# Output projection and routing of a two-layer mixture-of-experts backbone made one stage

## The chip, the cores and the metric

The kernel runs on one core of a Trainium2 chip. The metric is the time on the device, in microseconds (us); less is better. Five engines work beside each other: TensorE (PE in the profile; its weight loads are PEld), VectorE (DVE), ScalarE (ACT), GpSimd (POOL) and SyncE (SP, which here issues most of the transfers). Each runs its own list of instructions in order, and they wait for one another by semaphores.

## The reference

Two layers over 768 tokens (256 of context, 512 latent) of width 1024. Each layer mixes tokens in three ways (attention, a recurrence, a neighbourhood attention), joins the results through `w_out`, and then sends them through 16 experts, each of which chooses its own tokens. The part that the change touches:

```python
y_l = jnp.concatenate([oa_l, ob[:, n_ctx:], on_l], axis=-1) @ w_out[i]
x_l = x_l + m_l[2] * rms_norm(y_l, g_post_mix[i])
if need_ctx:                      # i < DEPTH - 1; the same for the context rows
    ...
h_l = modulate(rms_norm(x_l, g_pre_ffn[i]), m_l[3], m_l[4])   # h * (1 + scale) + shift
# ec_moe, for latent and context tokens apart:
aff = jax.nn.softmax((h @ w_router).astype(jnp.float32), axis=-1)
gate, idx = lax.top_k(aff.swapaxes(1, 2), cap)
```

The factors `m` come from a product of a conditioning vector with `w_mod` (1024 x 6144 per layer) plus a bias `b_mod`. The last layer's context rows are not part of the output.

## The kernel before

A layer is a sequence of blocks: first projection, attention, the recurrence (gates, chunks, readout), `mix_out`, `routing`, `experts`, `ffn_out`. All engines meet at the end of a block; a group of blocks ends besides with a clearing of its semaphores.

**`mix_out`** (L1684 to L1854) multiplies tiles of 128 tokens by `w_out`, four in the last layer, six otherwise. Weights and inputs are split into a high and a low half (`mo_w_hi`, `mo_w_lo`, `mo_mix_hi`, `mo_mix_lo`), so that a tile takes 48 matmuls 128x512 (L1736). The first two tiles are interleaved by the quarters of the weights, as ScalarE and VectorE split them (L1766, L1817). ScalarE then squares the result for the norm (L1777), VectorE scales it (`mo_z`, L1838), POOL adds it to the stream (L1852), ScalarE squares the sum for the next norm. Results stand in three buffers: a tile waits for the scaling of the third tile before.

**`routing`** (L1893 to L2026) follows as a block of its own: VectorE scales the six tiles by the next norm, POOL adds the shift (`PreNorm.gpsimd`), TensorE turns each tile (eight transposes, L1979, `rt_tp`), ScalarE keeps the turned tile (L1950) and TensorE multiplies it by the router's weights, with the tokens as the stationary operand (L1969). Softmax, the transposes of the affinities (L1986) and the search for the 32 or 64 best tokens per expert follow on VectorE; two transposes of the lists (L1993) end it. SyncE meanwhile clears `summed`, loads the first expert's gate weights (four parts of 1 MB, L1927), stores the normed tiles, loads two modulation chunks (2 MB each, L137, two slots), and the first expert's up weights (four parts of 1 MB, L1936).

**`Modulation`** (L113 to L205) makes one chunk of 512 factors: `multiply` (eight matmuls, partial sums by partition, L161), `keep` (ScalarE, L176), `join` (one matmul sums the partials, L169), `evict` (ScalarE, L183), `fold` (POOL adds the bias, L190, then for some chunks adds one, L196, and multiplies by a gain, L200), `store`. Four places use it: at the start, in the gates, in `routing` (chunks 10 and 11), and in `ffn_out` of layer 0 (four chunks of the next layer, named `nx`, their weights loaded at the end of the experts). In `ffn_out` (L2366) SyncE issues the six tiles of sums, the gate and then the rows of bias and gain; ScalarE squares the six tiles with `keep` and `evict` of three chunks in between (L2420); then come a root and twelve operations of VectorE (L2463, L2457).

Of the kernel before, what the change touches and what calls it, by code (L numbers as in the profile page):

```python
# [59 lines left out]
N_CST = 1028  # L60
# [52 lines left out]
class Modulation:  # L113
# [5 lines left out]
    def __init__(self, g, name, chunks, slots, rows=2):  # L119
        self.g, self.name, self.chunks, self.slots, self.rows = g, name, chunks, slots, rows  # L120
        self.w_loaded = [g.sem(f"{name}_w_loaded{s}") for s in range(slots)]
        self.b_loaded = [g.sem(f"{name}_b_loaded{s}") for s in range(rows)]
        self.product, self.kept, self.joined, self.evicted, self.chain, self.folded = (
            g.sem(f"{name}_{n}") for n in ("product", "kept", "joined", "evicted", "chain", "folded"))
        self.stored = [g.sem(f"{name}_stored{s}") for s in range(rows)]
        self.steps = 0

    def buffers(self, a, w, part, ps, sps):
        self.w, self.part, self.ps, self.sps, self.banks = w, part, ps, sps, len(ps)
        self.bias, self.gain, self.row = (a.sb(f"{self.name}_{n}", [2, self.rows, MOD_W]) for n in ("bias", "gain", "row"))  # L130
        return self

# [7 lines left out]
    def load_rows(self, sync, k, layer):  # L140
        g, c, b = self.g, self.chunks[k], k % self.rows
        if k >= self.rows:
            sync.wait_ge(self.folded, k - self.rows + 1)
        sync.dma_start(self.bias[:, b, :], at(g.b_mod, layer)[c * MOD_W:(c + 1) * MOD_W].partition_broadcast(2)
# [5 lines left out]
    def store(self, sync, k):  # L150
        c, b = self.chunks[k], k % self.rows
        sync.wait_ge(self.folded, k + 1)
# [12 lines left out]
    def join(self, pe, k):  # L165
        pe.wait_ge(self.kept, k + 1)
        if k >= self.banks:
            pe.wait_ge(self.evicted, k - self.banks + 1)
        pe.matmul(self.sps[k % self.banks], self.g.cst[:, O_SEL:O_SEL + 2], self.part[:, k % 2, :],  # L169
                  start=True, stop=True).then_inc(self.joined, 1)  # L170
# [13 lines left out]

    def fold(self, pool, k):
        section, b = self.chunks[k] // 2, k % self.rows
        row = self.row[:, b, :]
# [3 lines left out]
        if section in MOD_GAIN:  # L191
            if section in (1, 4):
                last.then_inc(self.chain, 1)
                self.steps += 1
                pool.wait_ge(self.chain, self.steps)
                last = pool.tensor_scalar(row, row, 1.0, None, ALU.add)  # L196
            last.then_inc(self.chain, 1)
            self.steps += 1
            pool.wait_ge(self.chain, self.steps)
            last = pool.tensor_tensor(row, row, self.gain[:, b, :], ALU.mult)  # L200
# [1477 lines left out]

def mix_out(nc, g, f, layer):

# [1009 lines left out]
```

## Time and profile before

| | |
|---|---|
| time, median of 3 runs | 2952.66 us (2949.57 to 2952.94) |
| time of the profiled execution | 2960.95 us |
| its span | 2959.1 us |
| TensorE busy | 2484.3 us, 84% |
| VectorE busy | 1880.0 us, 64% |
| ScalarE busy | 1350.5 us, 46% |
| POOL busy | 546.2 us, 18% |
| transfers | 568.36 MB, mean 192 GB/s |

Shares of busy time are averages over stages with different limits. The experts, some 40% of the span, run at 380 GB/s; the blocks between 757 and 915 us, and again between 2212 and 2337 us, are those that the change joins.

### The profile page before, as it was taken

To read this page: it belongs to the slowest core of one execution; us is meant where nothing else is said; L and a number is where in the kernel's file an instruction comes from. 1 tells how busy PE (TensorE), PEld (TensorE's weight loads), DVE (VectorE), ACT (ScalarE), POOL (GpSimd) and SP (SyncE) were. 2 spreads that over 40 slices of the span, in tenths; PEclk is the share of its full clock that TensorE was granted. 3 is DMA by queue.
4 is the path that set the end of the run, shared out by engine and by line. 5 is a ranking of instruction groups with operands and counts; after the bars stand their busy time and mean duration, and the time that the engine had idled before them with its cause. 6 is when DMAs were issued, how large, how long until landed. Compare 5 with 4: busy or idle time off the path is not lost. (4 is left out here: it accounts for less than half of the span.)

```text
span 2959.1 us, 55577 instructions
## 1 busy us (share of the span) xinstructions
PE 2484.3 (84%) x23204; PEld 1945.7 (66%) x23204; DVE 1880.0 (64%) x2239; ACT 1350.5 (46%) x1547; POOL 546.2 (18%) x426
## 2 busy tenths in 40 slices
PE   3998878797676999999938997868857699999994
PEld 1998655586564777777618995637846477777772
DVE  1342664664437999999834326656554499998995
ACT  2212544332324777777722115533322377777773
POOL 2011000543131111111012110034413111111100
PEclk7998996899767999999978999979967699999997
DMA  8110004102246999999952200040033699999993
GB/s 287 58 51 26 1 1 142 36 4 79 73 173 246 380 384 380 384 384 385 361 202 95 65 26 1 1 176 4 4 104 133 245 370 384 379 380 382 385 373 135
DMA packets 130244, 568.36 MB, mean 192 GB/s; under 512 B 12208, under 2 KB 35504, under 8 KB 80576
## 3 DMA queue, kind: packets, MB, share of 16 engines
q1 hardware_dynamic: 122864, 540.11, 47.7%
q0 software_dynamic: 7168, 25.17, 3.6%
q8 instruction: 164, 2.69, 0.4%
q14 instruction: 48, 0.39, 0.0%
HBM read 534.73 MB, written 33.65 MB: 192 GB/s over the span
## 5 line engine op out<-in xcount | busy, mean ns | idle before, releaser
L2207 ACT ACTIVATE ff_w_hi<-ff_w_raw 128x2048 fp32r<-128x2048 f32 x376 | 720.3, 1918 | 309.8 <-PE ex_gp L2131 127.9
L2254 DVE TENSOR_TENSOR ff_w_lo<-ff_w_raw,ff_w_hi 128x2048 fp32r<-128x2048 f32 x376 | 835.4, 2282 | 15.8 <-ACT ff_w_hi L2207 15.8
L2276 POOL DMA_INDIRECT summed<-xs,ex_sent x32 | 90.1, 2816 | 916.9 <-issue 684.3
L2125 PE MATMUL ex_up<-ff_w_hi,ex_xe_hi 128*96 128x512 f32 x512 | 203.9, 398 | 5.9 <-ACT ff_w_hi L2207 5.9
L2125 PE MATMUL ex_gp<-ff_w_hi,ex_xe_hi 128*96 128x512 f32 x512 | 204.8, 400 | 3.3 <-DVE ex_xe_lo L2309 3.3
L2125 PE MATMUL ex_yp<-ff_w_hi,ex_hidT_hi 128*96 128x512 f32 x512 | 202.5, 396 | 3.7 <-DVE ex_hidT_lo L2309 3.7
L2126 PE MATMUL ex_gp<-ff_w_hi,ex_xe_lo 128*96 128x512 f32 x512 | 203.2, 397 | 0.0
L2126 PE MATMUL ex_yp<-ff_w_hi,ex_hidT_lo 128*96 128x512 f32 x512 | 203.1, 397 | 0.0
L2126 PE MATMUL ex_up<-ff_w_hi,ex_xe_lo 128*96 128x512 f32 x512 | 202.3, 395 | 0.0
L618 PE MATMUL pj_ps<-pj_w_hi,pj_hT_hi 128*128 128x256 f32 (+1 forms) x576 | 163.9, 284 | 3.4 <-DVE pj_w_lo L543 3.4
L618 PE MATMUL pj_ps<-pj_w_hi,pj_hT_lo 128*128 128x256 f32 (+1 forms) x576 | 162.7, 282 | 0.0
L618 PE MATMUL pj_ps<-pj_w_lo,pj_hT_hi 128*128 128x256 f32 (+1 forms) x576 | 162.6, 282 | 0.0
L731 PE MATMUL at_pt_ps<-cst,at_e 128*128 128x128 f32 x624 | 111.8, 303 | 37.6 <-ACT at_pT L789 19.0
L2131 PE MATMUL ex_yp<-ff_w_lo,ex_hidT_hi 128*96 128x512 f32 x512 | 140.5, 396 | 0.0
L2131 PE MATMUL ex_up<-ff_w_lo,ex_xe_hi 128*96 128x512 f32 x512 | 140.3, 395 | 0.2 <-DVE ff_w_lo L2254 0.2
L2131 PE MATMUL ex_gp<-ff_w_lo,ex_xe_hi 128*96 128x512 f32 x512 | 140.4, 396 | 0.0
L1312 DVE TENSOR_TENSOR fm<-fm,rc_ps 128x512 f32<-128x512 f32 (+1 forms) x120 | 74.2, 632 | 99.8 <-PE rc_ps L1438 98.9
L821 DVE TENSOR_REDUCE at_mx<-at_sc_ps 128x1 f32<-128x768 f32 (+1 forms) x88 | 71.0, 807 | 77.6 <-PE at_sc_ps L718 77.6
L731 PEld LDWEIGHTS at_pt_ps<-cst,at_e 128*128 128x128 f32 x624 | 70.4, 148 | 73.0 <-issue 36.1
L618 PE MATMUL pj_ps<-pj_hT_hi,pj_w_hi 128*128 128x384 f32 x352 | 117.6, 334 | 0.0
L618 PE MATMUL pj_ps<-pj_hT_lo,pj_w_hi 128*128 128x384 f32 x352 | 117.6, 334 | 0.0
L618 PE MATMUL pj_ps<-pj_hT_hi,pj_w_lo 128*128 128x384 f32 x352 | 117.6, 334 | 0.0
(348 smaller groups left out, 5506.4 us busy)
## 6 DMA issues: line engine op xcount, KB each, us to landing
ff_w_raw<-w_e_gate SPq DMA_DIRECT2D x128, 1024.0 KB, 6.6
ff_w_raw<-w_e_up SPq DMA_DIRECT2D x128, 1024.0 KB, 10.0
ff_w_raw<-w_e_down SPq DMA_DIRECT2D x128, 1024.0 KB, 7.9
pj_w<-w_in SPq DMA_DIRECT2D x20, 1024.0 KB, 5.4
rk_pmh<-w_mod SPq DMA_DIRECT2D x8, 2048.0 KB
mod_w<-w_mod SPq DMA_DIRECT2D x4, 2048.0 KB, 15.0
rg_mod_w<-w_mod SPq DMA_DIRECT2D x4, 2048.0 KB
mo_w<-w_out SPq DMA_DIRECT2D x2, 4096.0 KB, 18.0
```

Of the source, the lines that this page charges most:

```text
L618: mm = pe.matmul(out, stationary, moving, start=(wk is whk and hk is hhk and k == 0), stop=(last and k == KD - 1))
L731: mm = pe.transpose(b.pt_ps[:, half, j, :], b.e[:, m % 4, kt * P:(kt + 1) * P], g.ident)
L821: link(dve.tensor_reduce(b.mx[:, m:m + 1], b.sc_ps[:, m % 2, 0:keys], AX_X, ALU.max))
L1312: dve.tensor_tensor(dst, dst, src, ALU.add).then_inc(s.inverse, 1)
L2125: pe.matmul(out[:, half, :], hi(2 * q + i), w_hi[:, i, cols], start=(q == 0 and i == 0), stop=False)
L2126: pe.matmul(out[:, half, :], lo(2 * q + i), w_hi[:, i, cols], start=False, stop=False)
L2131: mm = pe.matmul(out[:, half, :], hi(2 * q + i), w_lo[:, i, cols], start=False, stop=(q == 3 and i == 1))
L2207: act.activation(f.w_hi[:, n % HI_SLOTS, :, :], f.w_raw[:, n % RAW_SLOTS, :, :], ACT.Copy).then_inc(s.hi, 1)
L2254: eng.tensor_tensor(f.w_lo[:, n % HI_SLOTS, :, :], f.w_raw[:, n % RAW_SLOTS, :, :], f.w_hi[:, n % HI_SLOTS, :, :].bitcast(F32), ALU.subtra ...
L2276: pool.indirect_dma_start(g.summed[:, :], bass.IndirectOffsetOnAxis(sent[:, u:u + 1], 0), ye[:, u, :], None, compute_op=ALU.add).then_inc( ...
```

## The change

One function, `mix_route`, takes the place of `mix_out` and `routing`, as one block. Its body stands twice in the program, for six tiles in all layers but the last and for four tiles in the last layer, in which the norms, transposes and lists of the context tiles fall away too. In the body

- TensorE computes 48 products of tile n, then transposes tile n-2; from tile 3 on, the router's products of tile n-3 stand within the products of tile n. The router's weights, padded to 32 columns, are now the stationary operand and the turned tokens the moving one; four quarters of the partitions hold partial sums, which one more matmul adds up (`route`).
- results have two buffers in place of three; the weights' halves `w_out_lo` and `w_out_hi` lie where the experts' raw weights will lie.
- the addition to the stream and the shift are VectorE's.
- SyncE loads modulation chunk 10, the gate parts and the up parts after the last tile's products (`made`), and chunk 11, through the same slot, last.

In `Modulation` the bias is a second matmul of the join (one row of ones against the bias), so the join waits for the rows; gain chunks are finished by one instruction of VectorE (`scale`), in `mix_route` by an eviction and one multiplication on POOL. `PreNorm` in the first projection adds its shift on VectorE too. The load of the output gate moves from the readout to `mix_route`.

```diff
     def join(self, pe, k):
+        b = k % self.rows
         pe.wait_ge(self.kept, k + 1)
+        pe.wait_ge(self.b_loaded[b], 32 * (k // self.rows + 1))
...
         pe.matmul(self.sps[k % self.banks], self.g.cst[:, O_SEL:O_SEL + 2], self.part[:, k % 2, :],
-                  start=True, stop=True).then_inc(self.joined, 1)
+                  start=True, stop=False)
+        pe.matmul(self.sps[k % self.banks], self.g.cst[0:1, O_HB:O_HB + 2], self.bias[:, b, :],
+                  start=False, stop=True).then_inc(self.joined, 1)
...
+    def scale(self, dve, k):
...
+        dve.scalar_tensor_tensor(self.row[:, b, :], self.sps[k % self.banks], float(self.chunks[k] // 2 in (1, 4)),
+                                 self.gain[:, b, :], ALU.add, ALU.mult).then_inc(self.gained, 1)
...
-        last = pool.tensor_tensor(row, row, self.bias[:, b, :], ALU.add)
...
+        pool.tensor_tensor(self.row[:, b, :], self.row[:, b, :], self.gain[:, b, :], ALU.mult).then_inc(self.gained, 1)
...
+def mix_route(nc, g, f, layer):
...
+        ps = a.ps("mo_ps", [P, 2, D])
...
+        m = Modulation(g, "rt_mod", [10, 11], 1, pooled=True)
...
+            with eng.If(layer < DEPTH - 1):
+                body(all_tiles)
+            with eng.If(layer == DEPTH - 1):
+                body(last_tiles)
...
+                    for n in range(N - 1):
+                        store(n)
+                    sync.wait_ge(s.made, N)
+                    m.load(sync, 0, layer)
+                    for n in range(LEAD):
+                        sync.dma_start(f.w_raw[:, n, :, :], lead_part(g, layer, n)).then_inc(f.w_loaded[n], 16)
+                    sync.wait_ge(s.next_squared, N)
+                    for k in range(MOD_HERE):
+                        m.load_rows(sync, k, layer)
+                    store(N - 1)
+                    for n in range(LEAD, RAW_SLOTS):
+                        sync.dma_start(f.w_raw[:, n, :, :], expert_part(g, layer, 0, n - LEAD)).then_inc(f.w_loaded[n], 16)
...
+                m.load(sync, 1, layer)
...
+                    for n in range(2, N):
+                        pe.wait_ge(s.m_lo, n + 1)
+                        pe.wait_ge(s.scaled, n - 1)
+                        for k in range(KD):
+                            part(n, k)
+                            if n >= 3 and k == 2:
+                                if n == 3:
+                                    pe.wait_ge(s.rows_loaded, 80)
+                                route4(n - 3)
+                            if n >= 3 and k == 5:
+                                route(n - 3)
+                        turn(n - 2)
...
+                        act.activation(junk[:, :], ps[:, n % 2, :], ACT.Square, accum_out=st[:, 0, n:n + 1]).then_inc(s.squared, 1)
+                        act.wait_ge(s.var, n + 1)
+                        act.activation(st[:, 2, n:n + 1], st[:, 1, n:n + 1], ACT.Sqrt).then_inc(s.root, 1)
+                        if n + 2 < N:
+                            high(tiles, n + 2)
+                        if n >= 2:
+                            keep_hT(n - 2)
...
+                        dve.tensor_tensor(x[:, t, :], x[:, t, :], z[:, n % 2, :], ALU.add).then_inc(s.added, 1)
+                        if n + 2 < N:
+                            low(tiles, n + 2)
...
+                        dve.tensor_tensor(hn[:, n % 2, :], hn[:, n % 2, :], f.shift[:, side, :], ALU.add).then_inc(s.shifted, 1)
...
-def routing(nc, g, f, layer):
...
                         if n in (1, 3, 5):
                             m.keep(act, n // 2)
-                            m.evict(act, n // 2)
+                            if not m.has_gain(n // 2):
+                                m.evict(act, n // 2)
...
+                with dve.If(layer < DEPTH - 1):
+                    m.scale(dve, 2)
                 dve.wait_ge(s.squared, NT)
```

On TensorE, before, from the last product of the output projection on: `rt_tp` are the transposes of a tile, `rt_lps` the router's products, `rt_aps` the affinities' transposes, `rt_mps` and `rt_msps` the two modulation chunks.

```order
L1736 MATMUL mo_ps<-mo_w_lo,mo_mix_hi 128x512
L1710 UNCONDITIONAL_BRANCH
L1964 UNCONDITIONAL_BRANCH
L1979 MATMUL rt_tp<-cst,xs 128x128 x16
L1969 MATMUL rt_lps<-rt_wr,rt_hT 128x16 x8
L1979 MATMUL rt_tp<-cst,xs 128x128 x8
...
L1969 MATMUL rt_lps<-rt_wr,rt_hT 128x16 x16
L1986 MATMUL rt_aps<-cst,rt_aff 16x128 x6
L161 MATMUL rt_mps<-rt_mod_w,silu 32x512 x8
L169 MATMUL rt_msps<-rt_mod_part,cst 2x512
```

After, the same engine at the end of the six-tile body (`rt_lps4` are the router's four partial sums, `rt_lps` their sum):

```order
L1835 MATMUL mo_ps<-mo_w_lo,mo_mix_hi 128x512
L1847 MATMUL rt_tp<-cst,rt_hn 128x128 x8
L1857 MATMUL rt_lps4<-rt_hT,rt_wr 32x128 x8
L1862 MATMUL rt_lps<-cst,rt_parts 128x16
L1847 MATMUL rt_tp<-cst,rt_hn 128x128 x8
L1857 MATMUL rt_lps4<-rt_hT,rt_wr 32x128 x8
L1862 MATMUL rt_lps<-cst,rt_parts 128x16
L1847 MATMUL rt_tp<-cst,rt_hn 128x128 x8
L1857 MATMUL rt_lps4<-rt_hT,rt_wr 32x128 x8
L1862 MATMUL rt_lps<-cst,rt_parts 128x16
L1892 MATMUL mo_ps<-cst,rt_aff 16x128 x6
```

Six tiles' transposes stood behind the last product; now those of two do, with the router's products of three.

On SyncE, before, in `routing` (`ff_w_raw` are the experts' weights, `rt_mod_w` the modulation chunks):

```order
L1927 DMA ff_w_raw<-w_e_gate 128x2048
...
L1932 DMA normed<-xs 128x1024 x2
L137 ISA
L137 DMA rt_mod_w<-w_mod 128x8x512
L1932 DMA normed<-xs 128x1024
L137 ISA
L137 DMA rt_mod_w<-w_mod 128x8x512
L1932 DMA normed<-xs 128x1024 x3
L1936 DMA ff_w_raw<-w_e_up 128x2048 x4
L153 DMA mod_rows<-rt_mod_row 2x512 x2
```

After, in the six-tile body and behind it (the modulation chunks now go into `xs`, their rows into `mo_junk2` and `mo_z`):

```order
L1801 DMA normed<-rt_hn 128x1024 x5
L156 ISA
L156 DMA xs<-w_mod 128x8x512
...
L1808 DMA ff_w_raw<-w_e_gate 128x2048
...
L1801 DMA normed<-rt_hn 128x1024
L1814 DMA ff_w_raw<-w_e_up 128x2048 x4
...
L156 ISA
L156 DMA xs<-w_mod 128x8x512
L172 DMA mod_rows<-mo_z 2x512 x2
```

The second chunk has moved behind the up parts, and everything from the first chunk on behind five normed tiles.

On ScalarE, before, in layer 0's `ffn_out` (L2420 squares, L176 `keep`, L183 `evict`):

```order
L2420 ACTIVATE fo_junk,fo_st<-xs 128x1024
L176 ACTIVATE fo_mod_part<-fo_mod_ps 128x512
L183 ACTIVATE nx_row<-fo_mod_sps 2x512
L2420 ACTIVATE fo_junk,fo_st<-xs 128x1024 x2
L176 ACTIVATE fo_mod_part<-fo_mod_ps 128x512
L183 ACTIVATE nx_row<-fo_mod_sps 2x512
L2420 ACTIVATE fo_junk,fo_st<-xs 128x1024 x2
L176 ACTIVATE fo_mod_part<-fo_mod_ps 128x512
L183 ACTIVATE nx_row<-fo_mod_sps 2x512
L2420 ACTIVATE fo_junk,fo_st<-xs 128x1024
```

After (L2452 squares, L199 `keep`, L206 `evict`):

```order
L2452 ACTIVATE fo_junk,fo_st<-xs 128x1024
L199 ACTIVATE fo_mod_part<-fo_mod_ps 128x512
L206 ACTIVATE nx_row<-fo_mod_sps 2x512
L2452 ACTIVATE fo_junk,fo_st<-xs 128x1024 x2
L199 ACTIVATE fo_mod_part<-fo_mod_ps 128x512
L206 ACTIVATE nx_row<-fo_mod_sps 2x512
L2452 ACTIVATE fo_junk,fo_st<-xs 128x1024 x2
L199 ACTIVATE fo_mod_part<-fo_mod_ps 128x512
L2452 ACTIVATE fo_junk,fo_st<-xs 128x1024
```

The squares keep their places; one eviction of three between them is gone, and the two that stay wait for joins that now wait for rows.

## Rows read from the trace of the kernel before

**Rows 1.** Windows by stage: from:to, length, busy (count), clock, DMA share, GB/s.

```profile
core 0: us, PE busy (x) PEld busy (x) DVE busy (x) ACT busy (x) POOL busy (x), PEclk, DMA share, GB/s
757.50:851.50 94.00, 70.23 (x288) 57.07 (x288) 27.55 (x30) 27.80 (x42) 15.20 (x6) 0.86 0.16 57
851.50:915.10 63.60, 39.75 (x188) 32.51 (x188) 37.57 (x61) 11.10 (x19) 23.81 (x11) 0.55 0.76 297
2211.70:2273.90 62.20, 45.48 (x192) 37.13 (x192) 20.20 (x22) 23.25 (x33) 10.45 (x4) 0.86 0.24 86
2273.90:2337.50 63.60, 38.79 (x188) 32.42 (x188) 37.58 (x61) 11.14 (x19) 23.84 (x11) 0.58 0.76 297
945.00:1000.00 55.00, 55.00 (x256) 39.53 (x255) 51.33 (x39) 38.66 (x24) 8.64 (x7) 1.00 1.01 378
```

**Rows 2.** Timeline, ScalarE: start, us, line, operation, out<-in, idle before and releaser.

```profile
758.15 1.06 ACT L1762 ACTIVATE mo_mix_hi<-xs 128x1024 fp32r<-128x1024 f32 x1 [0.63 <-PEq L1544]
...
785.46 1.06 ACT L1762 ACTIVATE mo_mix_hi<-xs 128x1024 fp32r<-128x1024 f32 x1 [18.11 <-PE mo_ps L1736]
786.43 1.01 ACT L1777 ACTIVATE mo_junk<-mo_ps 128x1024 f32<-128x1024 f32 x1
...
884.41 1.28 ACT L1952 ACT_TABLE_LOAD   x1
...
899.03 0.59 ACT L183 ACTIVATE rt_mod_row<-rt_msps 2x512 f32<-2x512 f32 x1 [1.11 <-PE rt_msps L169]
...
915.10 1.91 ACT L2226 ACTIVATE ff_w_hi<-ff_w_raw 128x2048 fp32r<-128x2048 f32 x1 [12.01 <-PEq L1918]
...
1508.08 1.04 ACT L2420 ACTIVATE fo_junk<-xs 128x1024 f32<-128x1024 f32 x1
...
2337.45 1.91 ACT L2226 ACTIVATE ff_w_hi<-ff_w_raw 128x2048 fp32r<-128x2048 f32 x1 [12.95 <-PEq L1918]
```

**Rows 3.** Timeline, VectorE.

```profile
541.76 0.20 DVE L1254 COPY rc_mk<-cst 128x64 f32<-128x64 f32 x1 [5.84 <-PEq L956]
...
788.31 1.28 DVE L1838 SCALAR_TENSOR_TENSOR mo_z<-mo_ps,mo_st,mo_gate 128x1024 f32<-128x1024 f32 x1
...
853.02 0.91 DVE L1999 MEMSET rt_zero<- 128x1024 f32 x1 [1.54 <-PEq L2524]
...
890.51 0.26 DVE L2003 TENSOR_REDUCE rt_sm<-rt_lps 128x6 f32<-128x96 f32 x1 [20.63 <-PE rt_lps L1969]
...
1518.17 0.17 DVE L2449 TENSOR_SCALAR fo_st<-fo_st 128x6 f32<-128x6 f32 x1 [28.49 <-ACT fo_junk L2420]
```

**Rows 4.** Windows: pace of products, one after a gap, the modulation's products, `ffn_out`.

```profile
788.00:809.80 21.80, 21.80 (x97) 17.82 (x96) 5.70 (x9) 5.85 (x12) 8.11 (x3) 1.00 0.00 1
816.50:820.00 3.50, 3.42 (x8) 2.75 (x9) 1.16 (x2) 0.00 (x0) 0.00 (x0) 0.50 0.00 0
893.60:897.20 3.60, 3.60 (x17) 0.60 (x16) 3.31 (x8) 0.00 (x0) 0.00 (x0) 0.50 1.02 420
1519.90:1540.00 20.10, 1.02 (x2) 0.09 (x2) 17.64 (x12) 7.72 (x14) 8.19 (x5) 0.56 0.40 157
2941.00:2955.20 14.20, 0.00 (x0) 0.00 (x0) 14.09 (x13) 0.00 (x0) 0.00 (x0) 0.50 0.37 148
```

**Rows 5.** Timeline, TensorE.

```profile
82.78 1.03 PE L602 MATMUL pj_tp<-cst,xs 128*128 128x128 f32 x8
...
816.58 0.79 PE L1736 MATMUL mo_ps<-mo_w_hi,mo_mix_hi 128*128 128x512 f32 x1 [6.65 <-DVE mo_mix_lo L1811]
...
1520.19 1.02 PE L169 MATMUL fo_mod_sps<-fo_mod_part,cst 128*2 128x512 f32 x2 [2.00 <-ACT fo_mod_part L176]
```

**Rows 6.** Timeline, SyncE's queue (SPq) and POOL.

```profile
538.69 1.25 POOL L200 TENSOR_TENSOR rm_row<-rm_row,rm_gain 2x512 f32<-2x512 f32 x1
...
1506.34 0.30 SPq L144 DMA_DIRECT2D nx_bias<-b_mod  x1
...
1515.72 1.27 POOL L190 TENSOR_TENSOR nx_row<-nx_row,nx_bias 2x512 f32<-2x512 f32 x1 [18.33 <-DMA nx_gain<-gains]
```

More of the change, by code:

```diff
@@ L142, in load_rows @@
         if k >= self.rows:
-            sync.wait_ge(self.folded, k - self.rows + 1)
-        sync.dma_start(self.bias[:, b, :], at(g.b_mod, layer)[c * MOD_W:(c + 1) * MOD_W].partition_broadcast(2)
+            self.wait_row(sync, k - self.rows)
+        sync.dma_start(self.bias[:, b, :], at(g.b_mod, layer)[c * MOD_W:(c + 1) * MOD_W].unsqueeze(0)
                        ).then_inc(self.b_loaded[b], 16)
@@ L1935, in _ @@
-                for n in range(LEAD, RAW_SLOTS):
-                    sync.dma_start(f.w_raw[:, n, :, :], expert_part(g, layer, 0, n - LEAD)).then_inc(f.w_loaded[n], 16)
+                with sync.If(layer == 0):
+                    sync.wait_ge(g.stream_copied, 32)
+                with sync.If(layer == 1):
+                    sync.wait_ge(g.stream_stored, 16 * NT)
+                load_mod_rows(sync, g, gate, 2, s.gates_loaded)
+                for t in all_tiles:
+                    sync.dma_start(x[:, t, :], g.stream[t * P:(t + 1) * P, :]).then_inc(x_loaded[t], 16)
@@ new lines, in _, with body, store @@
+                load_mod_rows(sync, g, f.gain, 4, s.rows_loaded)
+                load_mod_rows(sync, g, f.shift, 3, s.rows_loaded)
+                sync.wait_ge(s.wr_zeroed, 1)
+                sync.dma_start(f.wr[:, :, 0:NE], at(g.w_router, layer).rearrange("(k p) n -> p k n", p=P)).then_inc(s.rows_loaded, 16)
+                sync.wait_ge(s.zeroed, 1)
+                for t in range(NT):
+                    sync.dma_start(g.summed[t * P:(t + 1) * P, :], zero[:, :]).then_inc(s.cleared, 16)
+                def body(tiles):
+                    N = len(tiles)
+                    def store(n):
+                        t = tiles[n]
+                        sync.wait_ge(s.shifted, n + 1)
+                        sync.dma_start(g.normed[t * P:(t + 1) * P, :], hn[:, n % 2, :]).then_inc(hn_stored[n % 2], 16)
+                    for n in range(N - 1):
[10 more added lines that the diff above has]
+                        sync.dma_start(f.w_raw[:, n, :, :], expert_part(g, layer, 0, n - LEAD)).then_inc(f.w_loaded[n], 16)
+                    for i in range(2):
+                        sync.wait_ge(hn_stored[i], 16 * (N // 2))
@@ new lines, in keep_hT, with keep_parts @@
+                def keep_hT(n):
+                    if n >= 2:
+                        act.wait_ge(s.routed4, n - 1)
+                    for half in range(2):
+                        act.wait_ge(s.turned, 2 * n + half + 1)
+                        act.activation(hT[:, n % 2, 4 * half:4 * half + 4, :], tp[:, half, :, :], ACT.Copy).then_inc(s.hT_ready, 1)
+                def keep_parts(n):
+                    act.wait_ge(s.routed4, n + 1)
+                    if n >= 2:
+                        act.wait_ge(s.routed, n - 1)
+                    act.activation(parts[:, n % 2, :], lps4[:, n % 2, :], ACT.Copy).then_inc(s.parts_kept, 1)
@@ L2497, in ffn @@
                         for k in range(MOD_AHEAD)]
-        routing(nc, g, f, layer)
+        g.mo_gate = right.sb("mo_gate", [P, 2, D])
+        f.gain, f.shift, f.wr = right.sb("rt_gain", [P, 2, D]), right.sb("rt_shift", [P, 2, D]), right.sb("rt_wr", [P, KD, 32])
+        mix_route(nc, g, f, layer)
         rows.close()
+        w = Scope(nc, weights, "right")
         f.w_hi, f.w_lo = (w.sb("ff_w" + n, [P, HI_SLOTS, 2, D], F32R) for n in ("_hi", "_lo"))
```

596 lines of the change are left out of this document (273 added, 323 removed).

## The prediction, made before the changed kernel ran

> **What bounds the kernel now.** I read the busy table first; TensorE leads it, but that is an average over stages with different limits. The windows by stage say where the change acts [rows 1]. From 757.5 to 851.5 us (output projection, six tiles) TensorE holds 70 of 94 us; there the weights are split and then TensorE sets the pace. From 851.5 to 915.1 us (routing) TensorE is busy 40 of 64 us at a mean granted clock of 0.55, so it runs at its lower level (1.2 GHz) and waits; the transfers run at 297 GB/s, against 378 GB/s in a stretch of the experts, whose transfers never pause. Layer 1 has the same two stages, 62.2 and 63.6 us long. So 127 us of the span are routing in which no engine is full, and the experts behind it need the weights that are loaded during it. The time lines come next: where the stages begin and end, and what each first instruction waited for [rows 2, 3]; then the pace of the products and of small matmuls [rows 4, 5], and the rows of the two other stages the diff touches [rows 3, 6].
>
> The profiled execution took 2960.95 us at a span of 2959.1; the median of the runs is 2952.66. I make the sum against the profile and take off the 8.3 us between them at the end.
>
> **Layer 0, the fused stage.** The first conversion begins at 758.15 after 0.63 us of idle time; the block that ended there now ends with a clearing of semaphores, which at the edge between projection and routing takes 1.54 us [rows 3]. So +0.9. The first tile is complete at 785.46 [rows 2], now 786.4. Square to scaling takes 1.88 us (786.43 to 788.31) and the scaling 1.28 [rows 2, 3]. The addition and the low half of the third tile's input, which now stand behind it on VectorE, take 1.2 each (an estimate from the 1.28 of the scaling). With two result buffers in place of three and this order, tile 2 starts at 786.4 + 1.88 + 1.28 + 2.4 = 792.0. Tile 1 ends twelve products of 0.2247 us (21.80 / 97 [rows 4]) behind tile 0, at 789.1, so TensorE has a new gap of 2.9 us. The old gap of 6.65 us ahead of the fifth tile [rows 5] goes, since that tile's halves are now made two tiles ahead.
>
> A tile is 48 products, 10.8 us. Tiles 3 to 5 carry besides eight transposes (1.03 us, the row of such transposes in the first projection [rows 5]) and the eight router products of a tile three before it. These have the row as the stationary operand and 128 columns; no row shows that form, so I take the transposes' 1.03 us, plus 0.1 for the sum of the four parts; the ends are 0 and 2.1 (the same at half clock). That is 12.9 per tile: the sixth tile is complete at 792.0 + 10.8 + 3 x 12.9 = 841.5. The norms lie beside it: two squares, two scalings and two additions with their short steps take 9.9 us per tile by the durations above, less than 12.9, so nothing waits while that holds.
>
> **Its tail has two ends.** *The lists.* The last tile's chain (9.9) and its transposes, conversions and router products at the lower clock (5.0, estimated as four times 1.03 with two conversions of 0.6 partly beside them) give 856.4. From the first reduction of softmax to the experts' first conversion is 890.51 to 915.10, 24.6 us [rows 2, 3], the same code: 881.0.
> *The transfers.* SyncE may load nothing into the space of the split weights until the sixth tile is complete, and then issues: modulation chunk 10 (2 MB), four gate parts (4), the last normed rows (0.5), four up parts (4), chunk 11 (2), which has a single slot, and goes last. These are 12.5 MiB, 13.1 MB, at 378 GB/s [rows 1] 34.7 us, and 1.8 for the start: chunk 11 lands at 878.0. Behind it: its products, 3.6 us at half clock [rows 4], a conversion of 0.6, two join matmuls of 1.02, which the trace records in two pieces each [rows 5] (before: one), an eviction of 0.6 [rows 2], the gain multiplication of 1.25 on POOL and 1.8 for the store and the exit (538.69 + 1.25 to 541.76 in the gates [rows 3, 6]): 9.9. The experts then begin at 887.9. This one binds; against 915.10 that is **-27.2 us**.
>
> **Layer 1**, four tiles as before. The stage begins at 2211.7 and reaches its first complete tile 27.9 us behind that edge, plus 0.9; on ScalarE a table load of 1.28 us [rows 2] now stands ahead of the first conversion and another before the first root. 2241.8 + 5.6 + 1.28 = 2248.7 for tile 2 (gap of 4.2), then 10.8 + 12.9: 2272.4. The same tail of 46.4 (841.5 to 887.9) gives 2318.8 against 2337.45: **-18.6 us**. Its lists would be ready at 2311.9.
>
> **The modulation rows elsewhere.** The bias is now added by a second matmul, so a join waits for the rows. In the output of layer 0's experts these are issued at 1506.34 behind 3 MB of sums and the gate, and POOL's first addition waited for the second of them until 1515.72 [rows 6]. Now TensorE waits for this at the first join, and ScalarE stands behind it in its first eviction with five squares to come, 1.04 us each and 0.2 for reading out its sum [rows 2]. Joined at 1517.7 (two matmuls of 1.02), then eviction 0.6, two squares 2.5, conversion 0.6, join 2.1, eviction 0.6, two squares 2.5, conversion 0.6, square 1.24: 1528.4, or 1530.1 where the second chunk's products come late. Before, the squares ended by 1518.17 [rows 3]. VectorE has the first gain row ahead of the variance, +0.7. The chain is thus 10.7 to 12.4 late. What is given back: POOL was busy 8.2 us beside the twelve operations behind it, which took 17.64 us here and 14.09 in layer 1 without POOL [rows 4]; with one gain row of 0.7 among them, 2.9 less. Net +7.8 to +9.5, taken as **+8.5**.
> In the gates six joins are 1.02 longer each, 6.1 us for TensorE; POOL's last step there ends at 539.94 (538.69 + 1.25 [rows 6]) and VectorE begins the next stage at 541.76 after 5.84 us idle [rows 3]; these steps of POOL go, so nearly all of the joins is covered: +0.3 a layer (0 to 1.5), **+0.6**. The start modulation and the first projection end with other work (squares, the projection's weights): 0, and if that cover were gone, four joins, 4.1 us, for the first.
>
> **The clock.** After the 6.65 us gap eight products took 3.42 us at a granted clock of 0.50, where the pace is 0.2247 each [rows 4, 5]: the fall cost 1.6 us. The stage now has gaps of 2.9 and 4.2 us, shorter than any whose fall I can point to. Each may cost 0 to 1.6; I take **+1.6** for both, the middle.
> The Trainium skill (TensorE: Matmul & The Clock Gate, section HAM oscillation — how this bites in real kernels) tells of a kernel that was throttled again after each wait for data, which speaks against two new gaps: by it the term would be the whole 3.2 us, by the row of a longer gap alone it stays open between 0 and that.
>
> **Sum.** -27.2 - 18.6 + 8.5 + 0.6 + 1.6 = -35.1 us. Span 2924.0, own time 2925.9, less the 8.3: **2918 us**.
>
> **Rivals.**
> *B, the lists end last.* If chunk 11's way is shorter, by a faster stream or a full clock in its products, the stages end at 881.0 and 2311.9 (-34.1 and -25.5): 2904 us. For it: 420 GB/s in a short window [rows 4]. Against: at 420 the transfers still end at 884.4, 3.4 us too late.
> *C, no join wait.* The rows of the following layer land well ahead of the squares; then the output stage gains 2.6 in place of losing 8.5: 2906 us. Against: the very landing is in the trace [rows 6], unless SyncE's issue moves with the stage.
> *D, a slow tail.* The transfers keep the 297 GB/s that routing showed as its mean [rows 1], which here takes 44.1 in place of 34.7 us, +9.4 in each layer: 2936 us. Against: that mean includes a start without transfers. The norms' chain beyond 12.9 us a tile would end near the same time: at 16 us, 3.1 over six tiles in all, 2936.
> *E, slower than before.* The interleaving breaks TensorE's stream so that the products of the new stage run at 1.2 GHz: 0.4275 in place of 0.2247 us (3.42 / 8 [rows 4]). All 480 products cost 97 us: 3015. It decides from 173 products on (35.1 / 0.203), 3.6 of the ten tiles. For it: routing as a whole ran at 0.55. Against: transposes and router products here lie between products without a wait, and tiles 2 and 3 of before keep 1.00 through 21.8 us [rows 4].
>
> **Chances and range.** Forecast 58% (its own range 2908 to 2927: the tail at 420 GB/s, -3.5 a layer; router products 0 to 2.1 a tile; the clock; the output stage), B 10%, C 10%, D 13%, E 6%, and 3% that overlap and waits cancel. Faster by over 0.2% (5.9 us, about what a measurement of this kernel can tell from no change): 0.91; within: 0.03; slower: 0.06. Range for 8 in 10: from B and C with a term to spare, 2894, to D with its spread, 2942.
>
> **What will show it.** Right: one stage from 757.5 to near 888, products of tiles 3 to 5 in 12.9 us with transposes between them, ScalarE's first weight conversion of the experts waiting for chunk 11's way and not for the lists, about 7 us after the lists; in the output of layer 0's experts an eviction on ScalarE that waits for a join until 1517.7 less the shift of the stage's start. Wrong: a granted clock well under 0.9 in the tiles (E), softmax lists as the last step (B), the gap between sixth tile and experts over 50 us (D), squares that end in ten us after the last sum (C).

## The result: faster, by half of what was forecast

The changed kernel takes 2936.20 us (median of 5 runs, 2929.52 to 2941.01) beside 2952.66 us before (2948.22 to 2954.68): ratio 0.995, interval 0.9933 to 0.9967. In a later series, on one chip, it was 2937.74 beside 2958.24 us, 0.9926 (0.991 to 0.9941). That is 16 to 21 us less where 35 were forecast; 2918 us lay outside what was measured, and 2936 inside the range of 2894 to 2942.

The profiled execution took 2941.01 us at a span of 2939.3. The line of busy times, to be set beside the table of before: POOL lost 168 us of work, the other engines hardly changed.

```profile
PE 2483.4 (84%) x23222; PEld 1897.5 (65%) x23222; DVE 1887.6 (64%) x2298; ACT 1348.1 (46%) x1549; POOL 378.6 (13%) x348
```

The stages that answer to [rows 1], in windows of the changed kernel: up to the last tile's products, and from there to the experts, in layer 0 and in layer 1.

```profile
core 0: us, PE busy (x) PEld busy (x) DVE busy (x) ACT busy (x) POOL busy (x), PEclk, DMA share, GB/s
756.48:842.70 86.22, 77.00 (x368) 61.01 (x369) 45.67 (x53) 29.65 (x50) 0.00 (x0) 0.92 0.36 141
842.70:896.30 53.60, 25.51 (x126) 8.94 (x124) 26.32 (x61) 11.96 (x22) 2.50 (x2) 0.59 0.64 246
2207.20:2270.00 62.80, 51.26 (x219) 40.58 (x220) 32.08 (x35) 22.70 (x31) 0.00 (x0) 0.86 0.47 178
2270.00:2316.30 46.30, 21.57 (x125) 8.81 (x123) 25.53 (x60) 11.97 (x23) 2.55 (x3) 0.64 0.73 284
```

The products with everything that lies behind them end 86.2 us into the stage; the tail is 53.6 us in layer 0 and 46.3 in layer 1, at 246 and 284 GB/s. The forecast had 46.4 for both tails. Its stage of layer 0 had the products end 82.5 us in (759.05 to 841.5).

A span is too coarse to see more, since single profiles of one kernel differ by up to 15 us. Most blocks vary less. The table gives the time from the first instruction of a block to the first of the next, worked out from the timelines of two profiles of each kernel (the second of before is the first experiment, the second of after the last one). Only the row of the experts' output ends at another mark, the first product of the next projection, since the instruction that comes first there is a conversion before and a transpose after.

| block | before | after | difference of means | forecast |
|---|---|---|---|---|
| gates, layer 0 | 58.0, 58.2 | 63.8, 64.2 | +5.9 | +0.3 |
| gates, layer 1 | 58.2, 59.4 | 61.0, 61.0 | +2.2 | +0.3 |
| readout with the edge behind it, both layers | 46.4, 46.0; 45.8, 46.5 | 47.6, 46.7; 47.9, 48.5 | +1.0, +2.0 | +0.9, +0.9 |
| projection out and routing, layer 0 | 156.9, 157.0 | 139.8, 138.4 | -17.9 | -28.1 |
| the same, layer 1 | 125.3, 125.7 | 109.0, 108.7 | -16.7 | -19.5 |
| experts, layer 0 | 589.8, 590.2 | 595.0, 597.6 | +6.3 | 0 |
| experts' output to the next product, layer 0 | 61.1, 61.5 | 68.5, 66.8 | +6.4 | +8.5 |
| clock, in the rows of the stages | | | | +1.6 |
| attention, layer 0 (not touched) | 204.0, 194.7 | 194.8, 193.8 | | |

The forecast column adds up to -35.1. The measured rows above the last add up to -10.8, and the mean spans of these profiles differ by as much (2951.7 and 2940.9). The medians of the runs, 16 to 21 us apart, are of other executions, and blocks that were not touched move by themselves (attention of layer 0: 194 to 204 us).

### The profile page after: what moved, and what is told of

Same layout as the page of the kernel before. It is cut to its first block and busy times, and to the rows that moved or that the text cites. A ratio compares the mean times of both kernels' runs of the same rounds, so it can differ in the third digit from the quotient of the medians.

```text
span 2939.3 us, 55579 instructions
## 1 busy us (share of the span) xinstructions
PE 2483.4 (84%) x23222; PEld 1897.5 (65%) x23222; DVE 1887.6 (64%) x2298; ACT 1348.1 (46%) x1549; POOL 378.6 (13%) x348
## 5 line engine op out<-in xcount | busy, mean ns | idle before, releaser
L1327 DVE TENSOR_TENSOR fm<-fm,rc_ps 128x512 f32<-128x512 f32 (+1 forms) x120 | 74.4, 633 | 102.7 <-PE rc_ps L1453 102.1
```

Source lines behind the costliest of these rows:

```text
L1327: dve.tensor_tensor(dst, dst, src, ALU.add).then_inc(s.inverse, 1)
```

## The experiments

Ten runs followed, two of them repeats. Each ratio below is against the kernel before; the changed kernel's are 0.995 and 0.9926. Theory at the outset: in layer 0 TensorE stood still for its own instructions, behind the jump over the other body. These are its rows in the changed kernel's tail (start, us, line, operation, idle before and what ended it):

```profile
859.97 1.45 PE L1892 MATMUL mo_ps<-cst,rt_aff 128*16 128x128 f32 x6 [1.79 <-DVE rt_aff L2026]
865.93 1.91 PE L180 MATMUL mo_ps<-xs,silu 128*32 128x512 f32 x2 [4.51 <-issue]
871.58 3.64 PE L180 MATMUL mo_ps<-xs,silu 128*32 128x512 f32 x14 [3.74 <-issue]
...
884.59 3.64 PE L180 MATMUL mo_ps<-xs,silu 128*32 128x512 f32 x16 [6.38 <-DMA xs<-w_mod]
```

Chunk 10's products (L180) come after a stand of 4.51 us and, after two pieces, one of 3.74 us more, both times for "issue": nothing that the profile shows. Then SyncE's queue: chunk 10's load, and chunk 11's, which may only go when those products are done.

```profile
842.87 0.39 SPq L156 DMA_DIRECT2D xs<-w_mod  x1
...
875.42 0.38 SPq L156 DMA_DIRECT2D xs<-w_mod  x1
```

And the windows around it. The stream ran at 417 GB/s (first window); it was over before chunk 11 was asked for, and the transfers then stood still (8 GB/s in the last window).

```profile
848.00:852.00 4.00, 2.48 (x22) 2.04 (x26) 2.83 (x4) 1.76 (x6) 0.00 (x0) 0.66 1.06 417
868.00:872.00 4.00, 0.42 (x4) 0.20 (x7) 3.83 (x9) 0.00 (x0) 0.00 (x0) 0.50 0.83 340
872.00:876.00 4.00, 3.30 (x15) 0.57 (x8) 3.83 (x10) 0.60 (x1) 0.00 (x0) 0.50 0.02 8
```

**The kernel before, once more.**

> The kernel before, profiled a second time. In the first pair of profiles the attention of layer 0, whose code the change does not touch, took 203.1 us before and 193.9 after, with a granted clock of 0.50 over its last 40 us in the one and over about half of that in the other. If this is a variation between executions, this profile shows another length between some 190 and 205 us, and the other untouched blocks (projection 210.2, chunks 169.7 and 177.0, experts 582.3 and 585.9) move by a few us too. If it belongs to the kernel before, the 203 us come again within 1 us.

2946.02 us, span 2944.3. Attention of layer 0 came back at 194.7 us, the chunks of layer 1 at 167.2 after 177.4; projections, experts and the two stages within 0.5 us. So about 9 us of a difference between two single profiles can lie in attention, where the granted clock was 0.50 over the last 40 us in the one profile and 0.54 to 0.86 in the other, and 10 us in the chunks of layer 1. This is why blocks are compared and not spans.

**Chunk 10's products in the body.** On TensorE:

```diff
                     mm.then_inc(s.aff_turned, 1)
+                    m.multiply(pe, 0)
+                    m.join(pe, 0)

                 by_layer(pe, body)
-                for k in range(MOD_HERE):
-                    m.multiply(pe, k)
-                    m.join(pe, k)
+                m.multiply(pe, 1)
+                m.join(pe, 1)
```

> The changed kernel, with the products and the join of modulation chunk 10 written into each of the two bodies, ahead of the branch that jumps over the other body; chunk 11's stay behind it. Theory: in layer 0 TensorE stood 4.5 and 3.7 us for its own instructions behind that jump, with the weights of chunk 10 long there; so the product begins at once behind the affinities' transposes, chunk 11's load is issued some 8 to 10 us earlier, while the stream of up parts still runs, lands at about 878 instead of 884.6 (of that profile), and the stage of layer 0 is 5 to 7 us shorter; layer 1, which had no such gap, stays within 1 us. Rival: chunk 10's weights land late since all transfers share the bandwidth; then the same products wait for the load in place of the jump, chunk 11 is issued no earlier than 874, and the time stays within 2 us of the changed kernel.

2924.10 us, ratio 0.9932 (0.9908 to 0.9956). The fused stage of layer 0 went to 132.3 us (139.8 and 138.4 in the changed kernel), that of layer 1 stayed at 109.0. TensorE's tail there:

```profile
853.47 1.45 PE L1892 MATMUL mo_ps<-cst,rt_aff 128*16 128x128 f32 x6 [1.79 <-DVE rt_aff L2027]
854.85 3.65 PE L180 MATMUL mo_ps<-xs,silu 128*32 128x512 f32 x16
...
872.15 3.64 PE L180 MATMUL mo_ps<-xs,silu 128*32 128x512 f32 x16 [10.98 <-DMA xs<-w_mod]
```

No gap ahead of the first products: chunk 10's weights had been there. The load of chunk 11 was issued 22.6 us after chunk 10's (32.6 in the changed kernel), and its products could begin 122.2 us into the stage (128.1). The rival, a late load of chunk 10, falls.

**The bodies swapped.** Is it the jump, or layer 0?

```diff
-            with eng.If(layer < DEPTH - 1):
-                body(all_tiles)
             with eng.If(layer == DEPTH - 1):
                 body(last_tiles)
+            with eng.If(layer < DEPTH - 1):
+                body(all_tiles)
```

> The changed kernel, with the last layer's body written ahead of the other, so that layer 1 and not layer 0 jumps over a body at the end of its own (layer 0 now jumps at the start of the stage, where TensorE waits 8 us for the split weights anyway). Theory: the stand of 4.5 and 3.7 us ahead of chunk 10's products is the price of fetching the instructions behind that jump while the transfers run at full rate; the fused stage of layer 0 falls from 139.8 to about 132, that of layer 1 rises from 109.0 to 113 to 117, and the whole stays within 4 us. Rival: it belongs to layer 0 (six tiles, or the first pass through that code); then 139.8 and 109.0 stay.

2944.03 us, 0.9977 (0.996 to 0.9995). In layer 0 the products follow at once (first row: 861.46, right behind the transposes that began at 860.08), in layer 1 the two stands appear:

```profile
861.46 2.81 PE L180 MATMUL mo_ps<-xs,silu 128*32 128x512 f32 x16
...
2284.65 1.92 PE L180 MATMUL mo_ps<-xs,silu 128*32 128x512 f32 x2 [5.10 <-issue]
2290.32 3.47 PE L180 MATMUL mo_ps<-xs,silu 128*32 128x512 f32 x14 [3.76 <-issue]
```

From the load of chunk 10 to the experts' first conversion it is now 47.8 us in layer 0 (53.5 in the changed kernel) and 52.1 in layer 1 (46.0). The stage of layer 1 is 112.1 us, a little under what was expected; that of layer 0 is 137.2 and not 132, since ScalarE's two table loads of 1.28 us moved into layer 0 with the order of the bodies, and its tail lost 5.7 us and not 8. The whole did not stay within 4 us of the changed kernel: by the ratios it is some 8 to 15 us slower, of which the two stages hold 1.3; where the rest lies stays open. But the stands go with the jump: settled. What TensorE waits for can be read off the transfers: the profile's queue q8 ("instruction") moved one packet of 0.02 MB in the microsecond from 863 and one in that from 869, each 2 to 3 us ahead of a start in the rows above, and none in between (the line of that queue in the two windows of the changed kernel: packets, MB, share):

```profile
q8 instruction: 1, 0.02, 6.4%
...
q8 instruction: 1, 0.02, 6.8%
```

The Trainium skill has the rule (Runtime: NRT & Kernel Launch, section Instruction fetch mechanics): instructions are fetched in blocks of 16 KiB, one after the other, and a taken branch to a place outside the blocks at hand makes the engine wait for a fetch. The trace agrees for the first stand: one packet of that size, and 4.5 us with the data stream at full rate. By the same section the step from one block to the next is mostly hidden. Behind this jump it was not: the second packet came only after TensorE had run dry, and cost 3.7 us.

**Rows first.** In the output of layer 0's experts:

```diff
+                with sync.If(layer < DEPTH - 1):
+                    for k in range(MOD_AHEAD):
+                        m.load_rows(sync, k, following)
                 for t in order:
                     sync.dma_start(y[:, t, :], g.summed[t * P:(t + 1) * P, :]).then_inc(y_loaded[t], 16)
...
                 with sync.If(layer < DEPTH - 1):
-                    for k in range(MOD_AHEAD):
-                        m.load_rows(sync, k, following)
```

> The changed kernel, with the bias and gain rows in the output of layer 0's experts issued ahead of the six tiles of sums. Theory: the first join waits 9.3 us for the rows and ScalarE's squares stand behind it; with the rows there, the squares end about 9 us earlier less what the eight rows cost the sums (0.3 us each at the issue, 2.4): the time from the last expert to the next projection is 6 to 8 us shorter. Rival: the wait only covers other things (the joins' second matmuls, products of the next chunk at the lower clock), and the stage gains less than 3 us.

2926.28 us, 0.9922 (0.9896 to 0.9948). Up to the next projection's first transpose the block took 50.8 us after 56.8 and 55.6: -5.4, just under the theory's 6 to 8 and clear of the rival's 3. The four other kernels that leave this code as it is took 58.2 to 60.2, so the wait may be worth more than these two profiles show. The wait that goes, in the changed kernel (it answers to [rows 6]): the first join waits 9.29 us for the last of the rows, ScalarE's eviction 11.32 us for the join, and the variance comes at 1516.51.

```profile
1500.55 1.87 PE L190 MATMUL fo_mod_sps<-fo_mod_part,cst 128*2 128x512 f32 x2 [9.29 <-DMA nx_gain<-gains]
...
1504.24 0.59 ACT L206 ACTIVATE nx_row<-fo_mod_sps 2x512 f32<-2x512 f32 x1 [11.32 <-PE fo_mod_sps L192]
...
1516.51 0.15 DVE L2483 TENSOR_SCALAR fo_st<-fo_st 128x6 f32<-128x6 f32 x1
```

With the rows first the same eviction:

```profile
1496.17 0.59 ACT L206 ACTIVATE nx_row<-fo_mod_sps 2x512 f32<-2x512 f32 x1 [3.75 <-PE fo_mod_sps L192]
```

**A join of one matmul.** The bias is left out of every modulation row.

```diff
-                  start=True, stop=False)
-        pe.matmul(self.sps[k % self.banks], self.g.cst[0:1, O_HB:O_HB + 2], self.bias[:, b, :],
-                  start=False, stop=True).then_inc(self.joined, 1)
+                  start=True, stop=True).then_inc(self.joined, 1)
```

> The changed kernel without the second matmul of the join, so the bias is left out of all modulation rows; the join's wait for the rows stays. Theory: in the gates TensorE is never idle between the first product and the last sum, so each of the six second matmuls costs its 1.02 us, and the fall of the granted clock that followed them goes with them (products 3.55 instead of 1.92 us): the gates (from the end of the attention to the first chunk: 64.7 and 66.4 us in the changed kernel, 58.9 and 63.0 before) get 6 to 10 us shorter in each layer, under the length of before. Rival: the lower clock has another cause, then the gates get 6 us shorter at most and the slow products stay. In the fused stage -2 us a layer, in the experts' output -3 us.

2906.43 us, 0.985 (0.9822 to 0.9878). Gates 54.1 and 54.1 us: -9.9 and -6.9, as the theory has it, and under the length of before. The six second matmuls are 6.1 us of that; the rest, 3.8 and 0.8, is in the main a lower clock in layer 0, and it goes with them. In the changed kernel (TensorE's row of the gates' last sums, then windows of two stretches, at 0.65 and 0.58):

```profile
531.24 4.75 PE L1086 MATMUL rg_z<-cst,rg_tmp 128*128 128x2 f32 x24
```

```profile
512.00:516.00 4.00, 3.27 (x17) 0.48 (x10) 3.67 (x3) 3.12 (x5) 0.00 (x0) 0.65 0.00 1
531.00:536.50 5.50, 4.98 (x25) 4.66 (x24) 0.86 (x2) 0.00 (x0) 0.00 (x0) 0.58 0.00 1
```

The fused stage of layer 0 fell by 6.6 us instead of 2: the products behind the jump stood once there, 4.51 us, and not twice. With two instructions fewer per join ahead of it the code lies elsewhere, and the second boundary no longer falls among those products. That was not foreseen; it fits the same mechanism, but where the boundaries lie was not traced. The experts' output took 54.8 us, -1.4 and not -3.

**The bias on VectorE.**

```diff
-        dve.scalar_tensor_tensor(self.row[:, b, :], self.sps[k % self.banks], float(self.chunks[k] // 2 in (1, 4)),
-                                 self.gain[:, b, :], ALU.add, ALU.mult).then_inc(self.gained, 1)
+        row = self.row[:, b, :]
+        last = dve.tensor_tensor(row, self.sps[k % self.banks], self.bias[:, b, :], ALU.add)
...
+        dve.scalar_tensor_tensor(row, row, float(self.chunks[k] // 2 in (1, 4)),
+                                 self.gain[:, b, :], ALU.add, ALU.mult).then_inc(self.gained, 1)
```

> The changed kernel, with the bias added on VectorE in the start modulation, the gates and the experts' output (join of one matmul that waits for no rows, one addition of 2x512 per chunk, 0.65 us, then the gain); the fused stage keeps the join of two matmuls. Theory: the second matmuls are what made the gates longer, so they return to 54 us in both layers (62.5 to 63.8 and 60.9 in the changed kernel, 54.0 and 54.1 without the bias), and in the experts' output of layer 0 ScalarE is no longer held by the join: 56.8 falls to 47 to 50. Rival: VectorE's six additions stand on the path of the gates, which then gain less than 4 us, and its two additions ahead of the variance wait for the rows as ScalarE did, so the output stage gains under 3.

2899.23 us, 0.9826 (0.98 to 0.9852). Gates 52.6 and 53.8 us, experts' output 47.5: the theory, on both counts. VectorE's additions wait for the rows, but nothing stands behind them, and the variance follows the last square at once:

```profile
1487.75 1.28 DVE L220 TENSOR_TENSOR nx_row<-fo_mod_sps,nx_bias 2x512 f32<-2x512 f32 x2 [25.06 <-DMA nx_gain<-gains]
1491.37 0.17 DVE L2492 TENSOR_SCALAR fo_st<-fo_st 128x6 f32<-128x6 f32 x1 [2.34 <-ACT fo_junk L2462]
```

The gates' last sums take 2.84 us there, at the full clock (4.75 above):

```profile
523.13 2.84 PE L1094 MATMUL rg_z<-cst,rg_tmp 128*128 128x2 f32 x24
```

**The third tile's halves early.** On ScalarE, and alike on VectorE:

```diff
                         act.wait_ge(s.made, n + 1)
+                        if n == 0:
+                            high(tiles, 2)
...
-                        if n + 2 < N:
+                        if 2 < n + 2 < N:
                             high(tiles, n + 2)
```

> The changed kernel, with the third tile's input halves made ahead of the first tile's square and scaling (as the kernel before orders them), so that TensorE waits 1.4 us less ahead of that tile (gap 1.5 instead of 2.9 us in layer 0, 2.5 instead of 4.2 in layer 1). Theory: the granted clock fell behind these gaps (matmuls at 0.43 instead of 0.233 us: 8 in layer 0, 13 in layer 1, 1.6 and 2.6 us), and with the shorter gap it does not, so the stage is 3.0 us shorter in layer 0 and 4.0 in layer 1. Rival: the fall hangs on something other than the length of the gap, and only the 1.4 us are won in each layer.

2933.64 us, 0.9948 (0.9933 to 0.9963). Fused stages 136.4 and 107.1 us: -2.7 and -1.8 against the means of the changed kernel. The gaps were 1.62 and 2.48 us (2.85 and 3.83 in the changed kernel). In layer 0 the theory holds: its third tile ran at half clock for some matmuls in the changed kernel (first window, 1.6 us behind the gap's end at 790.40), and at the full clock here (second kernel's window, 0.7 us behind the gap's end at 783.31).

```profile
792.00:794.00 2.00, 2.00 (x6) 1.61 (x5) 1.70 (x4) 0.31 (x2) 0.00 (x0) 0.50 0.03 8
```

```profile
784.00:788.00 4.00, 4.00 (x19) 3.22 (x18) 2.44 (x5) 2.35 (x5) 0.00 (x0) 1.00 0.01 4
```

In layer 1, behind the gap of 2.48 us, eight matmuls still ran at 0.43 us (13 before), and the gain of 1.8 is nearer the rival's 1.4 than the theory's 4.0.

**Two slots.** Chunk 11's weights go half into the two free tiles of `xs` and half into a new buffer, and both chunks are multiplied in the bodies.

```diff
-        m = Modulation(g, "rt_mod", [10, 11], 1, pooled=True)
+        half = a.sb("rt_mod_w", [P, KD // 2, MOD_W])
+        m = Modulation(g, "rt_mod", [10, 11], 2, pooled=True)
...
                     m.load(sync, 0, layer)
+                    m.load(sync, 1, layer)
...
                 by_layer(sync, body)
-                m.load(sync, 1, layer)
```

> The changed kernel, with both chunks' products and joins in the bodies (as in the product-in-body kernel) and a second slot for chunk 11, whose load is issued right behind chunk 10's. Theory: chunk 11's load, product and store then end long ahead of the lists, so the lists end the stage: 39.0 us behind the last tile's products plus 1 in layer 0 and 38.1 plus 1 in layer 1, against 53.6 and 46.2 in the changed kernel: -13.6 and -7.1 us, 126.2 and 101.9. Rival: the last up parts land later than the lists in either case, and what the stage gains the experts lose: their time grows by 5 us or more.

2920.02 us, 0.9893 (0.9865 to 0.992). Fused stages 126.3 and 102.1 us, within 0.2 of the theory; the experts lost nothing (592.5 and 590.7). The lists' transposes now wait for the lists alone (`DVEq`), and the experts' first conversion follows 1.2 us later:

```profile
883.79 0.26 PE L1908 MATMUL rt_lps<-cst,rt_chosen 16*96 16x16 f32 x1 [7.45 <-DVEq L2054]
```

```profile
885.00 7.31 ACT L2265 ACTIVATE ff_w_hi<-ff_w_raw 128x2048 fp32r<-128x2048 f32 x4 [8.03 <-PEq L1783]
```

**All four together** (bias on VectorE, both products in the bodies, two slots, early halves).

> The changed kernel with the four repairs together: bias added on VectorE outside the fused stage, both chunks' products in the bodies, a second slot for chunk 11, the third tile's halves early. If the four are independent, against the changed kernel's blocks (gates 63 and 60.9, fused stage 139.8 and 109.0, experts' output 57 to 60): gates 52.6 and 53.8, fused stage 126.3 - 3.2 = 123 and 102.1 - 1.9 = 100, output 47.5; together about -54 us from the profile's 2939, some 2885, and a median near 2882 (2936 - 54), 2.3% under the kernel before. Rival: the experts' transfers set a floor (the up parts of the first expert land 36 us behind the last tile in any case), and what the stages gain beyond that shows as a longer wait in the first expert: then 2892 or more.

2880.92 us (2879.83 to 2888.45) beside 2958.24: 0.9745 (0.9731 to 0.9759). Gates 53.2 and 54.0, fused stages 123.9 and 100.8, experts' output 46.4, experts 592.8 and 591.0: the sum of the parts, no floor. This kernel beats the changed one by 57 us.

**The changed kernel, once more.**

> The changed kernel once more, on the same chip and beside the combined one: a median between 2930 and 2941 us, 0.4 to 0.7% under the kernel before; in its profile the two stands of TensorE ahead of chunk 10's products in layer 0 again (4 to 5 and 3 to 5 us), and the gates at 61 to 64 us; the attention of layer 0 between 190 and 204 us, which tells how much of the difference between single profiles is not the change's.

2937.74 us. The stands were 4.51 and 3.99 us, the gates 64.2 and 61.0, attention of layer 0 193.8: as expected, but for 0.2 us in the gates.

## Why the prediction was wrong

**Layer 0, the fused stage (-28.1 in the table, measured -17.9).** In the changed kernel's first profile the stage is 11.0 us longer than forecast, 3.8 in its products and 7.2 in its tail. The products: counted from the first conversion, the sixth tile was complete after 86.2 us, and not 82.5. About 1.0 of this lies ahead of the third tile, 1.6 is the clock (below), and the rest is the pace, 11.4 us for the third tile without the clock's share and 13.1 for each behind it instead of 10.8 and 12.9; the norms stayed hidden beside them. The lists were ready at 881.6, 23 us behind the first reduction, and did not bind.

The step that failed is "chunk 11 lands at 878.0". Its working let TensorE reach chunk 10's products as soon as its list had them, and so had chunk 11's load queued in time behind the stream. TensorE's list has a second body in between, and the jump over it, put at nothing, cost 4.5 and 3.7 us at the moment when the single slot made everything wait for these products. Chunk 11 landed at 884.6, 41.9 us behind the sixth tile instead of 36.5. The way behind it took 11.7 us instead of 9.9, since the joins ran at half clock (3.7 us for two joins of two matmuls, forecast 2.0), and the experts began at 896.3. Products in the body give 6.8 us back, the swap of the bodies moves the stand. The diff shows the two bodies one behind the other; the sum has no term for the jump over the second.

**Layer 1 (-19.5 in the table, measured -16.7).** The tail was forecast at 46.4 and took 46.3 us, by the same working; there is no jump behind that body, and TensorE's products follow the transposes at once:

```profile
2287.64 1.02 PE L1892 MATMUL mo_ps<-cst,rt_aff 128*16 128x128 f32 x4 [1.69 <-DVE rt_aff L2026]
2288.59 3.64 PE L180 MATMUL mo_ps<-xs,silu 128*32 128x512 f32 x16
```

The 3.0 us that the stage is longer than forecast lie in its products, and 2.6 of them are the clock: behind the gap ahead of the third tile thirteen matmuls ran at 0.43 us.

**The clock (+1.6).** 1.6 us in layer 0 and 2.6 in layer 1, 4.2 in all, behind these gaps:

```profile
790.40 0.50 PE L1835 MATMUL mo_ps<-mo_w_hi,mo_mix_hi 128*128 128x512 f32 x1 [2.85 <-DVE mo_mix_lo L1971]
...
2242.82 0.79 PE L1835 MATMUL mo_ps<-mo_w_hi,mo_mix_hi 128*128 128x512 f32 x1 [3.83 <-DVE mo_mix_lo L1971]
```

The forecast took the middle between nothing and the row's 1.6 for each gap. Both gaps cost clock, and one cost more than 1.6; the shorter gap of the experiment, with the clock at 1.00 in layer 0, shows that the gap did it there. The Trainium skill (TensorE: Matmul & The Clock Gate, section HAM oscillation — how this bites in real kernels) tells of waits for data of about 3 to 5 us that each throttled their kernel again. The gap of 3.83 us agrees with it; the one of 2.85 is shorter than those waits, so the prediction's step from that section to the whole 3.2 carried it further than it goes, though this gap cost its 1.6 too.

**The gates (+0.6, measured +8.1).** The second step that failed. The cover came as it was worked out: from TensorE's last sum to the next stage it was 6.1 us and is 0.6, which pays for most of the six second matmuls, 6.1 us. What the sum left out is the rest of TensorE's work there. Its busy time in layer 0 (before, then the changed kernel):

```profile
482.79:541.72 58.93, 44.76 (x236) 22.66 (x236) 32.81 (x24) 25.21 (x39) 22.63 (x12) 0.78 0.62 220
```

```profile
471.83:536.53 64.70, 55.42 (x248) 24.32 (x248) 29.79 (x28) 23.20 (x34) 0.00 (x0) 0.75 0.57 200
```

Of the 10.7 us more, 6.1 are the second matmuls and some 4.5 a lower clock in stretches that follow them; in layer 1 it is 8.5, so 2.4 of clock. Between its first product and its last sum TensorE stood idle only 3.9 us before, so it had no room for this. In layer 0 its first product comes besides 1.7 us later behind the block's start, waiting for a load; so it does, by 1.2 to 2.0 us, in every kernel with the second matmuls, and why was not taken apart. With the bias on VectorE, all three went.

**The experts' output (+8.5, measured +6.4).** The step was right: the join waits for the rows, ScalarE's squares stand behind it. Counted from the first square, the scaling began 10.8 and 8.4 us later than before (forecast 10.7 to 12.4), and the squares of the sums ended 6.9 us later in the mean, so 2.7 came back on VectorE (forecast 2.9). The four other kernels with this code reach the next product after 68.8 to 71.2 us, so +6.4 is at the low end of what it costs.

**Not in the sum.** The experts of layer 0 took 2 to 8 us more in all ten profiles with the changed stage. In the changed kernel's first profile 2.8 us of the 5.2 lie in the first expert: behind the same wait of 2.96 us for a conversion, TensorE's granted clock stayed at 1.00 before (first window) and fell to 0.51 after (second window).

```profile
939.70:943.70 4.00, 3.34 (x14) 2.12 (x15) 3.59 (x2) 4.00 (x4) 0.00 (x0) 1.00 0.14 23
```

```profile
920.90:924.90 4.00, 3.02 (x7) 2.06 (x8) 3.04 (x2) 4.00 (x3) 0.00 (x0) 0.51 0.00 2
```

It fell so in layer 1 of the kernel before as well, and in layer 0 in five of the ten profiles with the changed stage. Another 1.3 us are the pace, 35.07 us per expert instead of 34.97, and 1.0 lies behind the last product. Why the clock falls in one profile and not in another, and why the pace changed, stays open. Likewise the readouts, 1.0 and 2.0 instead of 0.9.

**The rivals.** D's time (2936) came, and in layer 0 its sign, a tail of over 50 us, but not D: the stream ran at 417 GB/s; it was the transfer after it that was late. That the time fell inside the stated range is thus luck as far as layer 0 goes. B's condition, lists last, was brought about only by the second slot. C's join wait was there. E did not occur: the stages ran at 0.92 and 0.86.

## What to carry to other kernels

- A body written twice under two conditions puts a jump behind the first one. Look at what the engine does first behind it, and whether a transfer or another engine waits for that: here one chunk's products, moved ahead of the branch, were worth 7 us.
- A load that has to wait for an engine's work on the slot, and that is the last of a stream, should be given a slot of its own before anything else is counted: 13 us in layer 0 and 7 in layer 1 here, together with the product's place.
- Work taken from an idle engine is only free where the engine that gets it is not the path. In the gates of both layers the bias cost 17 us on TensorE, beside the kernel without it, and nothing on VectorE.

## What the runs showed of the hardware

- An instruction stand of 4.5 us behind a jump and 3.7 to 4.4 us at the next block of code, while data moved at some 420 GB/s. With other code ahead of the jump the second can go: the kernels without the second matmul and with the bias on VectorE had one stand (4.51 and 4.87 us) where the changed kernel has two.
- In the third tile TensorE's granted clock fell behind a gap of 2.85 us for 8 matmuls and behind 3.83 us for 13. With the early halves it did not fall behind 1.62 us, and behind 2.48 us for 8. The gap does not decide alone: behind one of 2.96 us in the first expert it fell in some profiles and not in others.
- In the gates the clock fell to 0.65 and 0.58 in two stretches behind joins with the bias as a matmul of one row; in the kernel with the bias on VectorE these sums ran at the full clock. Why it falls there was not taken apart and stays open.
